# Twelve page parts requested ahead of the sample attention, in memory given back by the bias tables

### Which function is being tuned?

```python
def trunk(x, past_len, cache_mla, page_table, swa_past, conv_past, mem_kv, w):
    ...
    for layer in range(DEPTH):
        if layer % 2 == 0:
            mla_past = None if cache_mla is None else cache_mla[i][page_table].reshape(B, past_len, KV_LORA + D_ROPE)
            h, rows, new_bufs = even_mixer(x, pos, past_len, mla_past, bufs, ...)
        else:
            h, new_st = odd_mixer(...)
        x = layer_norm(DEEPNORM_ALPHA * x + h, ...)
        x = layer_norm(DEEPNORM_ALPHA * x + mem_attend(x, mem_kv[layer], ...), ...)
        x = layer_norm(DEEPNORM_ALPHA * x + peer(x, ...), ...)

def mla_attend(q_pos, q_lat, q_rope, ckv, krope, k_pos):
    s = jnp.einsum('bqhc,bkc->bhqk', q_lat, ckv) + jnp.einsum('bqhr,bkr->bhqk', q_rope, krope)
    s = s.astype(jnp.float32) * MLA_SCALE
    s = jnp.where((k_pos[None, :] <= q_pos[:, None])[None, None], s, -jnp.inf)
    p = jax.nn.softmax(s, axis=-1).astype(ckv.dtype)
    return jnp.einsum('bhqk,bkc->bqhc', p, ckv)
```

### What was edited?

The tables of bias by distance give their memory back before the prompt attention, and the five further page slots are allocated there. All twelve parts are asked for ahead of the sample attention: 4 to 7 under one semaphore and 8 to 11 under a new one, part 7 after the bias table has been stored. The page numbers read ahead are those of parts 12 to 20 in place of 7 to 15. The sample attention then requests parts 12 to 31, and the first three sets of new rows at its start. The stages' banks of semaphores shrink from 38 to 36, for which the expert stages use one semaphore where they had two (the two renamings of semaphores for turns are of the same kind).

```diff
--- before.py
+++ after.py
@@ -34,8 +34,9 @@
 PAGE_ROW = KV_LORA + MLA_ROW
 PAGE_PARTS = 12
 GATHERING = 7
-PARTS_EARLY, PARTS_LATER = (0, 1, 2, 3), (4, 5, 6)
-PARTS_NUMBERED_AHEAD = tuple(range(7, 16))
+PARTS_EARLY, PARTS_LATER = (0, 1, 2, 3), (4, 5, 6, 7)
+PARTS_MORE = (8, 9, 10, 11)
+PARTS_NUMBERED_AHEAD = tuple(range(12, 21))
 SWA_GROUPS = ((128, 1), (512, 4), (2048, 16))
 SWA_H, SWA_D = 4, 128
 SWA_SCALE = SWA_D ** -0.5
@@ -102,6 +103,7 @@
         self.wq_landed = [ctx.enter_context(nc.semaphore(f"wq_landed{n}")) for n in range(4)]
         self.pages_early = ctx.enter_context(nc.semaphore("pages_early"))
         self.pages_later = ctx.enter_context(nc.semaphore("pages_later"))
+        self.pages_more = ctx.enter_context(nc.semaphore("pages_more"))
         self.bias_landed = ctx.enter_context(nc.semaphore("bias_landed"))
         self.w_ahead = [ctx.enter_context(nc.semaphore(f"w_ahead{n}")) for n in range(2)]
         self.n_ahead = 0
@@ -109,7 +111,7 @@
         self.mem_kv_stored = ctx.enter_context(nc.semaphore("mem_kv_stored"))
         self.zeros = self.sb(ctx, "zeros", [P, 512])
         (self.copies, self.zero_rows), self.n_copied = self.plan_copies(), 0
-        self.held, self.bank, self.blocks, self.bank_size = [], 0, 0, 38
+        self.held, self.bank, self.blocks, self.bank_size = [], 0, 0, 36
 
         names = [f"rows_landed{g}" for g in range(GATHERING)]
         self.gathered = {n: ctx.enter_context(nc.semaphore(n)) for n in names}
@@ -712,7 +714,7 @@
         self.mv = k.sb(ctx, name + "_norm_mean_var", [P, 3, 2])
         self.rstd = k.sb(ctx, name + "_norm_rstd", [P, 3])
         self.tile_done = k.sem(name + "_tile_done")
-        self.turned, self.taken = k.sem(name + "_turned"), k.sem(name + "_taken")
+        self.turned, self.taken = k.sem(name + "_norm_turned"), k.sem(name + "_taken")
 
     def load(self, sp):
@@ -1666,8 +1668,10 @@
                                ahead=(k.first_weights, k.first_landed, 16))
                     latent_stage(k, e, weights, bias)
                     query_stage(k, e, weights, pages, bias)
+            with ExitStack() as cm:
+                pages.place_more(cm)
                 mla_prompt(k, e, pages, bias)
-            mla_sample(k, e, pages)
+                mla_sample(k, e, pages)
             mla_values_stage(k, e)
         with ExitStack() as c1:
             swa_qT = k.sb(c1, "e_swa_qT", [P, 12, T])
@@ -1887,9 +1891,17 @@
         for n in PARTS_EARLY:
             self.load_part(sp, self.parts[n], self.k.pages_early, self.numbers(sp, n))
 
+    def place_more(self, ctx):
+        more = self.k.sb(ctx, "ms_pages_more", [P, PAGE_PARTS - len(self.parts), 4, PAGE_ROW])
+        self.parts = self.parts + [more[:, i] for i in range(PAGE_PARTS - len(self.parts))]
+
     def load_later(self, sp):
         for n in PARTS_LATER:
+            if n == GATHERING:
+                sp.wait_ge(self.k.by_dist_stored, 16)
             self.load_part(sp, self.parts[n], self.k.pages_later, self.numbers(sp, n))
+        for n in PARTS_MORE:
+            self.load_part(sp, self.parts[n], self.k.pages_more, self.numbers(sp, n))
         self.numbered = {n: self.numbers(sp, n) for n in PARTS_NUMBERED_AHEAD}
 
     def load_projection(self, sp):
@@ -1917,8 +1929,7 @@
     nc, io = k.nc, k.io
     with ExitStack() as ctx:
         mask = latent.mask
-        more = k.sb(ctx, "ms_pages_more", [P, PAGE_PARTS - GATHERING, 4, PAGE_ROW])
-        slots = latent.parts + [more[:, i] for i in range(PAGE_PARTS - GATHERING)]
+        slots = latent.parts
         pT = k.sb(ctx, "mls_pT", [P, 9, P])
         stat = k.sb(ctx, "mls_stat", [P, 2, 6])
         o_tok = k.sb(ctx, "mls_o_tok", [P, P])
@@ -1935,7 +1946,7 @@
         o_taken, o_turned, out_done = k.sem("mls_o_taken"), k.sem("mls_o_turned"), k.sem("mls_out_done")
         block = ctx.enter_context(k.block())
         C, PG = 3, 3
-        FIRST_PART = len(PARTS_EARLY) + len(PARTS_LATER)
+        assert len(slots) == PAGE_PARTS
 
         def slot(n):
             return slots[n % PAGE_PARTS]
@@ -1949,8 +1960,9 @@
                 wait(sp, v_used, 4 * (u - 2))
                 sp.dma_start(rnew[:, u % 3, :], io["mla_rows_sample"][0, u]).then_inc(new_landed[u % 3], 16)
 
-            load_new(0)
-            for n in range(FIRST_PART, 4 * DEC_B):
+            for u in range(3):
+                load_new(u)
+            for n in range(PAGE_PARTS, 4 * DEC_B):
                 wait(sp, v_used, n - PAGE_PARTS + 1)
                 latent.load_part(sp, slot(n), landed[n % PAGE_PARTS], latent.numbered.pop(n))
                 if n + len(PARTS_NUMBERED_AHEAD) < 4 * DEC_B:
@@ -1971,8 +1983,10 @@
                     pe.wait_ge(k.pages_early, 64 * len(PARTS_EARLY))
                 elif n in PARTS_LATER:
                     pe.wait_ge(k.pages_later, 64 * len(PARTS_LATER))
+                elif n in PARTS_MORE:
+                    pe.wait_ge(k.pages_more, 64 * len(PARTS_MORE))
                 else:
-                    pe.wait_ge(landed[n % PAGE_PARTS], 64 * ((n - FIRST_PART) // PAGE_PARTS + 1))
+                    pe.wait_ge(landed[n % PAGE_PARTS], 64 * (n // PAGE_PARTS))
 
             def q(u, t):
                 return latent.q[:, t, u].rearrange("p h s -> p (h s)")
...
-        landed, sub_landed = k.sem(name + "_landed"), k.sem(name + "_sub_landed")
+        landed = k.sem(name + "_landed")
...
-            sp.dma_start(subT, io["peer_subT"][layer]).then_inc(sub_landed, 16)
+            sp.dma_start(subT, io["peer_subT"][layer]).then_inc(landed, 16)
...
-            dve.wait_ge(landed, 16)
+            dve.wait_ge(landed, 32)
...
-                    pe.wait_ge(sub_landed, 16)
+                    pe.wait_ge(landed, 32)
```

More of the change, by code:

```diff
@@ L2508, in peer @@
         diff_ready, exp_ready, gated = k.sem(name + "_diff"), k.sem(name + "_exp"), k.sem(name + "_gated")
-        keys_turned, keys_ready = k.sem(name + "_keys_turned"), k.sem(name + "_keys_ready")
+        turned, keys_ready = k.sem(name + "_turned"), k.sem(name + "_keys_ready")
         u_landed = [k.sem(f"{name}_u_landed{s}") for s in range(NU)]
@@ L2515, in peer @@
         v_used = k.sem(name + "_v_used")
-        sum_ready, sum_turned = k.sem(name + "_sum_ready"), k.sem(name + "_sum_turned")
+        sum_ready = k.sem(name + "_sum_ready")
         rows_used, act_ready = k.sem(name + "_rows_used"), k.sem(name + "_act_ready")
@@ L2834, in take_keys @@
                     t0, n = TILES[i]
-                    act.wait_ge(keys_turned, i)
+                    act.wait_ge(turned, i)
                     act.activation(T3[:, :, t0 - D0:t0 - D0 + n],
@@ L2883, in _ @@
                 for part in range(2):
-                    act.wait_ge(sum_turned, 2 * i - 1 + part)
+                    act.wait_ge(turned, 2 + 2 * i - 1 + part)
                     act.activation(k.h[0:n, i, part * 512:(part + 1) * 512], k.ps[0:n, 2 + 2 * i + part, :], ACT.Copy)
@@ L2928, in turn_keys @@
                         mm = pe.transpose(k.ps[:, i, a * P:a * P + n], IJ[0:n, i, a, :], k.ident[0:n, 0:n])
-                    mm.then_inc(keys_turned, 1)
+                    mm.then_inc(turned, 1)
             def spread_gates(G):
@@ L2961, in turn_sums @@
                         if c % 4 == 3:
-                            mm.then_inc(sum_turned, 1)
+                            mm.then_inc(turned, 1)
             before.product(pe, 0)
```

### What does the profiler show before the change?

The page is one execution under the profiler, slowest core; times in us unless marked ns, Lnnn a source line. Parts: engine busy times, 40 slices in busy tenths (PEclk is TensorE's granted clock), DMA queues, the critical chain, the costliest instruction groups (busy, mean ns, idle before and its releaser), DMA issues. The chain is left out here.

```text
span 2744.3 us, 40408 instructions
## 1 busy us (share of the span) xinstructions
PE 2579.0 (94%) x16081; PEld 2148.5 (78%) x16081; DVE 1428.6 (52%) x3384; ACT 341.4 (12%) x997; POOL 621.2 (23%) x619
## 2 busy tenths in 40 slices
PE   7889987798999999999999999989999999999997
PEld 5564463346499999999999866464999999999997
DVE  2430020122379979995555321223799799855553
ACT  2210120012011112110000010121111111100000
POOL 0005000000004424454333000000044244533330
PEclk9799999899999999999999999999999999999999
DMA  7789959996919989999999796949099899999995
GB/s 241 240 289 284 364 218 400 406 362 256 404 42 353 373 319 344 353 335 410 409 409 408 278 372 219 373 169 347 1 366 378 313 347 356 333 410 409 409 409 197
DMA packets 249128, 885.35 MB, mean 323 GB/s; under 512 B 27386, under 2 KB 34714, under 8 KB 238143
## 3 DMA queue, kind: packets, MB, share of 16 engines
q1 hardware_dynamic: 169374, 606.97, 59.2%
q0 software_dynamic: 79568, 275.81, 26.7%
HBM read 863.33 MB, written 109.08 MB: 354 GB/s over the span
## 5 line engine op out<-in xcount | busy, mean ns | idle before, releaser
L2919 PE MATMUL ps<-xT,front 128*128 128x192 f32 x4096 | 685.8, 326 | 3.2 <-DMA front<-in_peer_uT 3.2
L2919 PEld LDWEIGHTS ps<-xT,front 128*128 128x128 f32 x4096 | 663.2, 190 | 7.4 <-DMA front<-in_peer_uT 6.1
L2945 PE MATMUL ps<-p0e_S,p_qT 128*128 128x192 f32 x2048 | 336.8, 327 | 5.5 <-DMA p_qT<-in_peer_v 5.5
L2945 PE MATMUL ps<-p1e_S,p_qT 128*128 128x192 f32 x2048 | 336.9, 327 | 4.9 <-DMA p_qT<-in_peer_v 4.9
L2945 PEld LDWEIGHTS ps<-p0e_S,p_qT 128*128 128x128 f32 x2048 | 332.4, 190 | 9.6 <-DMA p_qT<-in_peer_v 9.3
L2945 PEld LDWEIGHTS ps<-p1e_S,p_qT 128*128 128x128 f32 x2048 | 332.5, 190 | 9.0 <-DMA p_qT<-in_peer_v 9.0
L2695 DVE CUSTOM_DVE_ANT_0 front<-front,x_tok 128x1024 f32<-128x1024 f32 x256 | 309.8, 1218 | 8.1 <-DMA front<-in_peer_u,p0e_expert 2.7
L2596 POOL DMA_INDIRECT front<-in_peer_u,p0e_expert x128 | 154.0, 1203 | 383.6 <-DVE p0e_dots L2695 200.3
L2596 POOL DMA_INDIRECT front<-in_peer_u,p1e_expert x128 | 153.9, 1202 | 379.2 <-DVE p1e_dots L2695 199.7
L2706 DVE SCALAR_TENSOR_TENSOR h_tok<-front,p0e_dots,h_tok 128x1024 f32<-128x1024 f32 x127 | 163.1, 1284 | 141.8 <-DMA front<-in_peer_v,p0e_expert 141.0
L2706 DVE SCALAR_TENSOR_TENSOR h_tok<-front,p1e_dots,h_tok 128x1024 f32<-128x1024 f32 x127 | 163.2, 1285 | 141.5 <-DMA front<-in_peer_v,p1e_expert 140.6
(11 more groups left out here) (474 smaller groups left out, 2840.0 us busy)
## 6 DMA issues: line engine op xcount, KB each, us to landing
front<-in_peer_uT SPq DMA_DIRECT2D x256, 512.0 KB, 7.0
p_qT<-in_peer_v SPq DMA_DIRECT2D x256, 512.0 KB, 7.3
out_swa_sample<-in_cache_swa_w SPq DMA_DIRECT2D x32, 2040.0 KB, 22.7
e_ring<-in_mla_pages SPq DMA_DIRECT2D x84, 272.0 KB, 4.8
e_ring<-in_swa_kT SPq DMA_DIRECT2D x16, 1024.0 KB, 9.4
e_arena<-in_swa_v SPq DMA_DIRECT2D x16, 1024.0 KB, 14.1
out_swa_sample<-in_cache_swa_w SPq DMA_DIRECT2D x8, 2016.0 KB, 30.6
e_ring<-in_attn_w_in SPq DMA_DIRECT2D x6, 2048.0 KB, 36.3
```

Of the source, the lines that this page charges most:

```text
L2919: mm = pe.matmul(k.ps[:, SB[i % len(SB)], 0:TD], ur[:, i % NU, c, :], k.xT[:, c, D0:T], start=(c == 0), stop=(c == KC - 1))
L2945: mm = pe.matmul(k.ps[:, c // 2, c % 2 * TD:(c % 2 + 1) * TD], vr[:, i % NV, c * P:(c + 1) * P], S[:, i, :], start=False, stop=(i == STEPS ...
```

### How fast was the old version?

| | |
|---|---|
| median of three runs | 2753.02 us |
| span of the profiled execution | 2744.3 us |
| PE busy over the span | 94% |
| DVE, ACT, POOL busy | 52%, 12%, 23% |
| prompt attention | 67.1 to 99.6 us |
| sample attention | 99.7 to 206.7 us |

### Did it help?

The edit cost 0.52% of the run time.

The changed kernel took 2769.16 us (median of six runs, 2764.80 to 2772.21), against 2752.25 us (median of six, 2748.99 to 2761.22) for the kernel before on the same chip. The ratio is 1.0052 with a 95% interval of 1.0041 to 1.0064: slower, by 11 to 18 us, with 14.3 us by the ratio itself. The forecast was slower, 2761 us.

What follows compares the result with a forecast made beforehand. The prediction took one chain as the bound: prompt attention, a barrier all engines must reach, then sample attention. SyncE's late arrival added 8.0 us and nothing was gained, giving 2761 us, with a range of 2753 to 2768.

Steps and rivals of the forecast that it cites:

- SyncE held the barrier: Between prompt and sample attention: SyncE, with more work, arrives near 107.6, 8.0 us after the barrier of before.
- SyncE's slack: End of the prompt attention: SyncE drains at 90.5, the barrier falls at 99.6, so 9.1 us are spare.
- what five parts cost SyncE: Prompt attention: five more parts with their numbers add 5 x (2.03 + 1.39) = 17.1 us to SyncE.
- something that might delay GpSimd: Prompt attention: 5.6 MB more pages beside the bias copies may hold GpSimd's end back to about SyncE's arrival, near 107.6.
- nothing is gained in the sample attention: Sample attention: no TensorE wait shows for parts 7 to 11; part 19's chain, with its 3.38 us wait, keeps its length.
- The rival in the prediction: Sample attention: freer DMA queues let the page chain run ahead, removing middle units' waits, about 2747 us; faster had chance 0.09.
- Its reserve: After TensorE's longer idle time the clock may rise a little later, or DMA be a little freer; no size given.

### Why was the prediction right on the direction and short on the size?

**Main cause: SyncE held the barrier between the prompt attention and the sample attention.** Its drain moved from 90.5 to 113.5 us, while the other engines were ready at 99.2 before and 98.5 after; TensorE stood idle for 15.44 us, ended by the barrier (0.78 before), and the prompt attention grew by 14.6 us (32.5 to 47.1). The kernel took 1.0052 of the time before, 14.3 us more, where the prediction had 8 us. With the five further parts requested inside the sample attention again, and everything else of the change kept, the kernel took 2754.06 us, 1.0002 of the kernel before (0.9991 to 1.0013). The median of the changed kernel, 2769.16 us, lies 1.2 us above the upper end of the forecast range, 2768; the ratio applied to the 2753.02 us from which the forecast was made gives 2767.3, just inside. The direction and the path were reasoned; that the size came out so near the range's end shows a term that was too small.

**Right: SyncE's slack, 9.1 us.** The prediction set SyncE's end at 90.5 against a barrier at 99.6. What SyncE does in the stage is a plain sum of instructions, and it is paid in full from there on. Reading nine sets of page numbers took about 12.5 us before (77.9 to 90.5) and after (101.1 to 113.5). With these nine readings moved into the sample attention, where SyncE waits for the first slot anyway, the barrier fell at 102.7 and the kernel took 2757.89 us.

**Wrong in size: what five parts cost SyncE.** The prediction took 5 x (2.03 + 1.39) = 17.1 us, 2.03 for the four requests of a part and 1.39 for reading its numbers; the changed kernel needed 23.1 (77.9 to 101.1). The 2.03 us is what SyncE needs when nothing holds a request up. In the changed kernel GpSimd's three copies that spread the bias table were in flight (issued from 67.1 to 69.4 us, up to 27.9 us to land), and single requests took up to 3022 ns in place of 333. With those copies moved to the next stage the twenty requests took 16.0 us with none above 341 ns, in place of 21.5, and the stage was 6.4 us shorter (40.7 us); the kernel took 2764.09 us, 1.0040 of the kernel before, which against 1.0052 is not clear of noise. The prediction did name the copies, but only as something that might delay GpSimd, which was over at 97.5 and never held the barrier.

The price was not taken from a quiet stretch: the 2.03 us were measured from 68.8 us on, when the same copies were already in flight. What differed is how much was waiting. The twelve requests of that stretch took at most 532 ns each, but their pages took up to 15.8 us to land, against 4.6 with the copies moved away. The changed kernel added its requests behind this backlog, and the first eight of them took 10.3 us in place of 5.5, the twelve behind them 9.7 in place of 8.9. With two parts ahead in place of five, the requests took 11.1 us and not 5.5, SyncE's drain came at 102.7, and the kernel took 2757.09 us. So 5.6 to 5.8 us of being held up were paid with two parts as with five, mostly by the parts requested first. That mends the sum: 23.1 - 9.1 = 14.0, and SyncE arrived 13.9 us after the old barrier (113.5 - 99.6). Why the hold-up starts at just that request no run shows.

The page "DMA: Bandwidth & Descriptors" of the Trainium skill, in the section "Issuing engines are not separate DMA queues", says that transfers started by SyncE and by GpSimd run on the same 16 DMA engines and interleave. The traces fit it: SyncE's twenty requests took 21.5 us beside GpSimd's copies and 16.0 us without them. The next sentence of that page of the Trainium skill calls the sequencer's time to start a transfer usually small beside the transfer. Without the copies the trace agrees, 0.33 us to issue against a median of 3.9 us to landing; but in front of a barrier the time to issue adds up over twenty requests, and beside the copies one of them took 3.0 us.

**Right: nothing is gained in the sample attention.** Before the change TensorE never waited for parts 7 to 11: in the first 51 us of the sample attention it paused only for the barrier (0.78 us) and for ScalarE (3.75 us). It then waited 3.38 us for part 19, at the end of a chain that starts when the first slot comes free and then runs at the pace at which SyncE requests and reads numbers. After the change, the chain starts 22.9 us behind the barrier (21.8 before), requests its first four parts in 13.29 us (13.16 before), comes to part 19 after 27.3 us (25.9 before, so it did not quite keep its length), and the wait is 3.19 us. The rival in the prediction, that freer DMA queues let this chain run ahead and bring the kernel to 2747 us, would have shown as waits gone, and they did not go: in the kernel that asked ahead but read its numbers later, DMA was as free, and TensorE still waited 3.18 us for that part.

**Small and open: the sample attention was 3.1 us longer, 109.5 against 106.4.** The prediction put this at nothing. Its reserve, that the clock might rise later after the longer idle time, is not what happened right behind the barrier: the granted clock of TensorE over the first 5 us of the stage was 0.58 after the change and 0.51 before, near its lower level, 1.2 GHz, in both. About one microsecond was lost later, in the first sequence (its value matmuls begin 21.6 us behind the barrier, 20.5 before). There TensorE pauses 3.75 us in both kernels, for the first maximum and exponential, and these are the 5 us behind the pause in the changed kernel, in the kernel before, and in the one with all five parts requested in the sample attention again (columns: stretch and length, busy us of PE, PEld, DVE, ACT and POOL, granted clock, DMA share, GB/s):

```profile
125.38:130.38 5.00, 5.00 (x16) 2.57 (x18) 0.60 (x4) 1.19 (x2) 0.00 (x0) 0.50 0.01 3
```

```profile
111.71:116.71 5.00, 5.00 (x32) 3.15 (x34) 0.60 (x4) 1.19 (x2) 0.00 (x0) 0.69 0.88 293
```

```profile
110.21:115.21 5.00, 5.00 (x16) 2.58 (x18) 0.60 (x4) 1.19 (x2) 0.00 (x0) 0.50 0.95 321
```

The clock was 0.50 after the change and 0.69 before, but it was 0.50 as well where none of the five parts was asked for early, and there the stage took only 105.9 us. So the lower clock here is not tied to asking early. The rest lies in the waits for pages of the middle sequences, which add up to 8.8 us after and 6.4 us before. In the three other kernels that asked early for parts the stage took 108.1 to 108.8 us. So asking early seems to cost the sample attention 2 to 3 us more, each read from one trace, but no run isolates why. With the 14.6 us of the prompt attention this makes 17.7 us in these two traces, near the upper end of the 11 to 18 us that the ratio of the times allows.

### What carries over to other kernels?

A prefetch put in front of a barrier costs the time of the engine that issues it, and that engine has to reach the barrier too: sum up its requests, its register loads and what else stands in its stream, and compare the end with the engine that comes last. Before more is asked for early, look for a wait for just that data; a later wait at the end of a chain of slots that come free one by one is not shortened by it. And when a request is priced by a row, look at how long its data took to land, too: here four requests took 2.0 us beside another engine's large copies, but landings of up to 15.8 us in place of 4.6 already showed a backlog, and the twenty requests added behind it took 5.5 us longer than without the copies.

### What did the runs show of the hardware?

A request of 272 KB mostly occupied SyncE for 0.33 us. Beside copies of 1 MB each, started by GpSimd, and with pages taking 7 to 13 us to land, single requests of the changed kernel took up to 3.0 us, and up to 3.8 us in the other kernels that asked ahead; no other instruction of SyncE started in that time. Without such copies in flight a single request now and then took 1.1 us (at 126.1 us in the kernel before) or up to 1.9 us (at 59.4 in the changed kernel), for which no run shows a cause. Reading four page numbers into registers took it 1.39 us, about two thirds of what the four transfers themselves took to issue (2.03 us).
